# A streaming encoder trunk on one core: the SiLU of the last convolution tile ahead of the first gate tiles, and the gate load ahead of two state loads

**Profile.** One profiled execution on the slowest core, in us unless ns is written; L12 is line 12 of the kernel. 1 busy time (PEld: TensorE's weight loads), 2 busy tenths in 40 slices (PEclk: granted clock), 3 DMA queues, 4 the chain that ended last, 5 costly groups with the idle time before them and its releaser, 6 DMA issues.

```text
span 2194.3 us, 33598 instructions
## 1 busy us (share of the span) xinstructions
PE 2066.6 (94%) x13453; PEld 1878.6 (86%) x13453; DVE 871.4 (40%) x1115; ACT 429.6 (20%) x670; POOL 920.7 (42%) x584
## 2 busy tenths in 40 slices
PE   6999999889999999989999999999589899999997
PEld 5999988889999999989988654745489899999996
DVE  4554655552222002469902455556322322210125
ACT  3242333221111001122113232322100211100011
POOL 4333332254444554555533122423344545544453
PEclk9999999999999999999999999999899999999998
DMA  4121212112222222232224275584522122222222
GB/s 169 59 94 59 82 51 82 54 54 77 76 76 73 72 76 77 86 135 68 101 103 152 84 270 199 190 279 148 201 93 76 58 77 68 75 77 77 77 72 92
DMA packets 81879, 224.35 MB, mean 102 GB/s; under 512 B 6288, under 2 KB 11280, under 8 KB 81040
## 3 DMA queue, kind: packets, MB, share of 16 engines
q1 hardware_dynamic: 73152, 202.94, 27.4%
q10 hardware_dynamic: 8656, 20.39, 2.6%
HBM read 170.06 MB, written 53.25 MB: 102 GB/s over the span
## 4 chain that ended last, share of the span: by engine, by line
PE 82%; DVE 8%; DMA 4%; ACT 3%; POOL 2%; issue 1%; SPq 0%; DVEq 0%; POOLq 0%; ACTq 0%
PE psd L210 11%; PE psd L214 11%; PE psd L217 11%; PE psd L215 11%; PE psd L211 11%; PE psd L216 11%; DVE ntmp L284 2%; PE psm L389 2%; PE psm L1309 1%; PE psd L1205 1%; DMA c_s<-CsB 1%; PE psd L1194 1%; PE psd L1131 1%; DMA CsB<-st_c 1%; DMA wraw<-w 1%
## 5 line engine op out<-in xcount | busy, mean ns | idle before, releaser
L1846 POOL CAST whi<-wraw 128x1024 fp32r<-128x1024 f32 x224 | 237.2, 1059 | 913.0 <-PE psd L217 487.7
L1848 POOL TENSOR_TENSOR wlo<-wraw,whi 128x1024 fp32r<-128x1024 f32 x224 | 543.3, 2425 | 17.9
L210 PE MATMUL psd<-xh,whi 128*128 128x320 f32 x1280 | 406.0, 317 | 20.0 <-ACT xh L257 14.1
L214 PE MATMUL psd<-xl,whi 128*128 128x320 f32 x1280 | 401.9, 314 | 10.9 <-POOL xl L292 8.9
L211 PE MATMUL psd<-xh,whi 128*128 128x320 f32 x1280 | 398.5, 311 | 0.0
L217 PE MATMUL psd<-xh,wlo 128*128 128x320 f32 x1280 | 397.9, 311 | 0.0
L216 PE MATMUL psd<-xh,wlo 128*128 128x320 f32 x1280 | 397.9, 311 | 0.0
L215 PE MATMUL psd<-xl,whi 128*128 128x320 f32 x1280 | 397.8, 311 | 0.0
L210 PEld LDWEIGHTS psd<-xh,whi 128*128 128x128 f32 x1280 | 242.8, 190 | 24.3 <-issue 23.7
L214 PEld LDWEIGHTS psd<-xl,whi 128*128 128x128 f32 x1280 | 242.5, 189 | 19.4 <-POOL xl L292 14.0
L211 PEld LDWEIGHTS psd<-xh,whi 128*128 128x128 f32 x1280 | 243.3, 190 | 0.8 <-issue 0.2
(11 more groups left out here) (370 smaller groups left out, 2897.8 us busy)
## 6 DMA issues: line engine op xcount, KB each, us to landing
wraw<-w SPq DMA_DIRECT2D x224, 512.0 KB, 3.3
CsA<-st_c SPq DMA_DIRECT2D x8, 1024.0 KB, 6.3
CsB<-st_c SPq DMA_DIRECT2D x8, 1024.0 KB, 7.3
c_s<-CsA SPq DMA_DIRECT2D x8, 1024.0 KB, 7.4
c_s<-CsB SPq DMA_DIRECT2D x8, 1024.0 KB, 9.3
z_kept<-zb ACTq DMA_DIRECT2D x16, 320.0 KB, 2.2
ztp<-st_c SPq DMA_DIRECT2D x4, 1024.0 KB, 7.7
CsC<-st_c SPq DMA_DIRECT2D x4, 1024.0 KB, 7.6
```

The lines of the kernel that those rows point to most:

```text
L210: pe.matmul(o0, wh, x0, start=st, stop=False)
L214: pe.matmul(o0, wh, l0, start=False, stop=False)
L1846: pool.tensor_copy(whi[s][:], wraw[s][:]).then_inc(w_high, 1)
L1848: pool.tensor_tensor(wlo[s][:], wraw[s][:], whi[s][:].bitcast(F32), ALU.subtract).then_inc(w_split, 1)
```

**Timings so far.**

| | before |
|---|---|
| median of 3 runs | 2194.54 us (2194.51 to 2196.08) |
| profiled execution | 2196.08 us, span 2194.3 us |
| TensorE (PE) busy | 2066.6 us, 94% |
| VectorE (DVE) busy | 871.4 us, 40% |
| ScalarE (ACT) busy | 429.6 us, 20% |
| GpSimd (POOL) busy | 920.7 us, 42% |
| chain that ended last | PE 82%, DVE 8%, DMA 4%, ACT 3%, POOL 2% |
| main queue (q1) | 202.94 MB, 27.4% of 16 engines |

**Task.**

```python
h = _rmsnorm(x, norm_mix)
xm, zg = jnp.split(h @ w_up1, 2, axis=-1)          # 1024 -> 2 x 2048
xc = silu(conv_b + causal_conv4(xm, conv_w))
q, k, v = blockdiag(xc, w_q1), blockdiag(xc, w_k1) * 512 ** -0.5, blockdiag(xm, w_v1)
gin = concatenate([q, k, v])
ig, logf = gin @ w_ig + b_ig, log_sigmoid(gin @ w_fg + b_fg)
hC, C, n, m = _mlstm_chunked(q, k, v, ig, logf, C0, n0, m0)   # 4 heads, C is 512 x 512 per stream
hC = head_layernorm(hC) * mlstm_norm + mlstm_skip * xc
x = x + (hC * silu(zg)) @ w_down1
```

**Modification.** Two moves within the order of one engine's program; no instruction is added or taken away. On ScalarE the SiLU of convolution tile 15 is issued before gate tiles 0 and 1 are drained, and no longer after them. On SyncE, in each head, the load of `ztp` from `z_kept`, with its wait for the store of unit 1, is issued before the load of unit 6 and the store of unit 3, and no longer behind the load of unit 7.

```diff
                     for s in range(2):
                         self.evac_x(a, i, s)
                         self.silu_x(a, 2 * i + s - 1, (s + 1) % 2)
+                self.silu_x(a, CI - 1, 1)
+
                 def gate_tile(i, s):
...
                 for s in range(2):
                     gate_tile(0, s)
-                self.silu_x(a, CI - 1, 1)
                 with a.Fori(1, Z_FIRST // 2) as i:
...
                     for u in range(3):
                         store(h, u)
+                    sp.wait_ge(self.cst["E"], 16 * (h + 1))
+                    sp.dma_start(ztp[:], io["z_kept"][KH * h:KH * (h + 1), :, 0:SEQ].rearrange("k p c -> p k c"))\
+                        .then_inc(self.zin, 16)
                     load(h, 6)
                     store(h, 3)
                     load(h, 7)
-                    sp.wait_ge(self.cst["E"], 16 * (h + 1))
-                    sp.dma_start(ztp[:], io["z_kept"][KH * h:KH * (h + 1), :, 0:SEQ].rearrange("k p c -> p k c"))\
-                        .then_inc(self.zin, 16)
                     store(h, 4)
```

**Outcome.** Slower: a run takes 0.57% more time than it did.

| | before | after |
|---|---|---|
| median | 2196.04 us (2194.51 to 2196.32, 5 runs) | 2206.23 us (2203.43 to 2209.43, 5 runs) |
| ratio, 95% interval | | 1.0057 (1.0045 to 1.0068) |
| profiled execution | 2196.08 us, span 2194.3 us | 2209.56 us, span 2207.7 us |

The ratio is +12.5 us (9.9 to 14.9). It is taken over 14 executions of the changed kernel and not only the five of the table, so it differs from the ratio of the medians; a fifteenth, at a granted clock of 0.65, took 2944.47 us and is left out as slow. The kernel became slower, and its median lies above the forecast range.

The account below looks back on a forecast made before the run. TensorE was taken to bound the up-projection, and DMA to set some waits in the heads. 2194.5 + 7.8 (first edit, the SiLU) - 3.0 (gate load) = 2199.3 us; predicted 2199.5 us, range 2195.5 to 2203.5.

Parts of the forecast that it names:

- The step on the stall: Up-projection: gate tile 0's drain, late behind the SiLU, makes TensorE stand for 5.6 us, once, before gate tile 2.
- The step on the clock: Up-projection, after TensorE's pause: granted clock 0.50 for 3 to 5 us, costing about 2.2 us more.
- the two pauses that the forecast went by: Earlier pauses of 3 us and 12.6 us, each read as followed by a granted clock of 0.50 for 3 to 5 us.
- The step that failed: mLSTM heads: the earlier gate load gains 0.5 us in each of four heads and 1 us at CsF, -3 us.
- The delay: mLSTM heads: the early gate load holds back the next CsA load and the CsB store by up to 1 us per head.
- The gain on the load of CsB: mLSTM heads: the CsB load no longer shares queues with the gate load; part of the 0.5 us net per head.
- The gain behind it: mLSTM heads: stores behind the CsB load end earlier, 1 us at the CsF wait; the tail's weight loads give no more.
- strongest opposite case: mLSTM heads: CsB waits vanish nearly whole, taking back 10 us or more, time about 2192 us; chance of faster 0.04.

**Why the prediction was wrong.**

The prediction added 7.8 us for the SiLU and took 3 us off for the gate load: 2199.5 us, against 2194.54 us for the kernel before. Measured was a ratio of 1.0057 (1.0045 to 1.0068), +12.5 us, with a median of 2206.23 us, above the range of 2195.5 to 2203.5.

**The main cause of the slowdown is the SiLU put ahead of the drain of gate tile 0.** TensorE writes its output tiles to two PSUM pairs in turn and needs a pair drained before it comes round. ScalarE works in order, and the last convolution, which VectorE computes and the SiLU waits for, was ready only about 4 us after TensorE had wanted gate tile 0's pair back, so the drain behind the SiLU held TensorE for 5.50 us. The SiLU moved alone measured +8.6 us (5.7 to 11.4); put one place later, between gate tiles 0 and 1, it measured a ratio of 1.0002, with no stall. In the traces the stage from the SiLU of convolution tile 14 to the first head's first softmax piece takes 139.2 us without the early SiLU and 147.3 us with it.

**The step on the stall was right.** Forecast was one stall of 5.6 us; the trace has 5.50.

**The step on the clock was right, and its size nearly.** Forecast were 2.2 us; the stage grew by 8.03 to 8.07 us, so 2.5 us are left beside the stall. Behind it the granted clock was 0.50, 1.2 instead of 2.4 GHz, for 4.9 us, and 4.9 us at half speed lose 2.45 us. Of the two pauses that the forecast went by, the one of about 3 us (2.88 us) was followed by 0.59 over the next 3 us and not by 0.50 throughout; the size came out all the same. The Trainium skill, "TensorE: Matmul & The Clock Gate", section "Part 1: The HAM clock gate (the "warmup" mystery)", says that the clock is set by how busy the engine has lately been; this trace agrees, with 0.50 behind the idle 5.50 us and 1.00 from 1093 us on.

**The step that failed is the gate load.** In each head SyncE issues, in this order, the store of CsA, the load of CsA, the store of CsB and the load of CsB, 1 MB each; each load waits for the store of its own buffer to land, and TensorE waits for the load of CsB. The prediction let the early gate load (1 MB too, now right behind the store of CsA) fill idle queue time, hold back the CsA load and the CsB store by up to 1 us, and then give more back, because the load of CsB would no longer share the queues with it and the stores behind it would end earlier: -3 us. The heads took +3.6 us instead, and these 6.6 us are most of the 7.5 us by which the forecast was off (+5.0 and +12.5). The term had three parts:

- The delay was sized nearly rightly. In the second head the CsA store took 5.09 us instead of 4.17 and the CsB store 9.67 instead of 8.78, so the load of CsB went out 1.4 us later behind the CsA store. In the other heads it was 0.2, 1.2 and 0.9 us.
- The gain on the load of CsB did not exist. Its matmuls start 6.15 to 6.33 us after its issue with the change, and started 5.5 to 6.0 us after it before, when the gate load was issued 0.4 us behind it. Taking the gate load away did not leave this load alone: the 1 MB store of CsC, until then second behind it, is now issued 0.4 us behind it. That this is why nothing was gained was argued, not tried. With the gate load issued between the CsB store and the CsB load, the start came 6.2 to 7.3 us after the issue. The Trainium skill, "DMA: Bandwidth & Descriptors", section "Queues, rings and completion order", says that each DMA engine takes the descriptors of a ring in the order of the ring. By the runs this order did not shield a transfer from one issued right behind it: with the gate load there the CsA store took about 5.1 instead of 4.15 us in three heads of four, and the CsB store 0.3 to 0.5 us more than in the kernel before in three heads of four and the same in the second (8.77 and 8.78 us).
- The gain behind it was partly real. ScalarE's 3.7 us wait for the CsF store is gone, but TensorE had waited only 0.6 us for ScalarE there. The last head became 1.8 us shorter on average; it ends with the wait for the split weights of the down-projection, whose loads are issued when the last CsA store has landed, and for these the prediction had counted nothing.

The waits of TensorE for CsB rose from 9.3 to 14.9 us, and that is what outweighed the gains: in the first three heads they grew by 4.1 us, and these heads by 4.9. It costs clock too: in the kernel before the granted clock of the 3 us behind the wait was 0.68 in the first head (a wait of 3.30 us), 0.59 in the second (2.88 us) and 1.00 in the third (1.58 us); with the change it was 0.50 to 0.59 in the first three heads (3.57 to 4.50 us) and 1.00 in the last (3.02 us). In the last head the longer wait for CsB cost nothing, as TensorE stood 8.49 us for the weights behind it. In sum the heads, up to the first matmul of the down-projection, took 349.16 us on average in three traces with the early load and 345.57 us in four without: +5.4 us in the first three heads and -1.8 us in the last.

**What stays open.** The load moved alone measured +8.3 us (5.5 to 11.2), and with the SiLU out of the way, on another chip, +6.4 us (3.3 to 9.4): more than the 3.6 us of the heads. The four traces with a moved load are 3.5 us late on average already at the SiLU of convolution tile 14, where nothing had been changed, and there the granted clock of 370 to 380 us was 0.58 to 0.63 against 0.83 to 1.00 in the four others. 3.6 + 3.5 us would make the measured sum. But it is one trace for each kernel, the times of one kernel spread over 10 us (2188.7 to 2198.45 for the kernel before in 23 runs), and no run shows how a transfer in the heads could act on a stage that runs earlier. The kernel with the gate load behind the CsB store does not fit a steady cost well: its trace was 3.6 us late there and its heads 1.5 us longer, 5.2 us in sum, and it measured +2.6 us (0 to 5.0). With SyncE's wait for unit 1 moved and not the load there was nothing of it: that instruction started at 1076.85 us, with a clock of 0.83, and the ratio was 1.0005. The cause of these 3.5 us was not found. Without them the account of the changed kernel is 8.0 + 3.6 = 11.6 us, inside the measured interval of 9.9 to 14.9.

The prediction's strongest opposite case, that the waits for CsB would vanish, was the furthest from what happened: they grew by 5.6 us.

**What to carry to other kernels.**

On an engine that works in order, an instruction that waits for a slow producer must not stand ahead of one that drains PSUM for TensorE, unless the pair is not wanted before that producer is done: the place one tile later cost nothing, this place 8 us. The stall is not the whole price; the slower clock behind it added nearly half as much again.

In a chain of store, load, store, load, where each load waits for the store of its buffer, a transfer issued right behind the first store delayed it, by 0.9 us in three heads of four, and all that followed. Taking the transfer out from behind the last load gave this load nothing; another transfer moved up in its place.

A wait that became shorter is a gain only if what ends it came earlier. Here TensorE's last wait fell by 4.1 us while the weights that ended it came 3.0 us later.

**What the runs showed that had not been expected.**

- The load of CsB was no faster with the 1 MB gate load taken away behind it: 6.15 to 6.33 us from issue to first use, against 5.5 to 6.0.
- The CsA store was slowed by a load issued 0.4 us behind it, 5.09 us instead of 4.17 in the second head; the CsB store, with the CsA load issued 0.4 to 0.9 us ahead of it, by less: 8.77 against 8.78 us in the second head, 8.43 against 7.91 in the third, with the gate load 0.4 us behind it.
- A wait of 3.02 us left the granted clock at 1.00 in the next 3 us, in the last head of the changed kernel; one of 2.88 us in the kernel before was followed by 0.59.
- One kernel's time spreads over about 10 us from run to run (2188.7 to 2198.45 in 23 runs), and the eight traces, one of each kernel, differ by up to 6.5 us at the SiLU of tile 14 (1073.44 to 1079.90), ahead of any changed instruction; the granted clock of 370 to 380 us was anywhere from 0.58 to 1.00. An effect of 3 us needs the marks of several traces; one pair would have put +3.0 us of the first 1079 us on the change.
